# Dilated attention heads: the row sums' inverses are applied to the outputs instead of to the probabilities

## The diff under test

In the dilated heads the probabilities are turned as the exponential leaves them. GpSimd multiplies the identity by the column of inverses of each head (a diagonal), TensorE multiplies a matrix of ones with the diagonal, which lays the inverses along the 64 rows of the head, ScalarE copies the result of four steps to SBUF, and VectorE multiplies the finished outputs by it. The scaled values, their squares and their low parts are then made from SBUF. The turning of the values moves for the near heads from the first of the four steps to the last, since a PSUM bank is shared. The ring of the first loads has 8 semaphores instead of 12.

```diff
--- before.py
+++ after.py
@@ -47,7 +47,7 @@
 SLAB = KT * P
 RING = 3
 MOD_SLABS = DEPTH * 6 * KT
-MOD_RING = 12
+MOD_RING = 8
 MOD_GROUP = 4
 MOD0 = 16
 MOD0_GROUPS = MOD0 // MOD_GROUP
@@ -288,6 +288,8 @@
     s2 = sb("s2", [P, 2, TX], WRAW_O + RAW3[2] * SLAB * 4)
     p2 = sb("p2", [P, 6, TX], SCR)
     rkept = sb("rkept", [P, TX], SCR + 10240)
+    dg = sb("dg", [P, 8, P], HLO_O)
+    rb = sb("rb", [P, TX], HLO_O + 4096)
 
 
     below = sb("below", [P, P], headones_o)
@@ -499,6 +501,12 @@
     T_LAG, O_LAG = 2, 4
     PAIRS2 = 2 * NH2
     UNIT2 = TX // 2
+    FAR = 4
+    FAR_PAIRS = 4 * FAR
+    def scaled_nth(t):
+        return STEPS2 // 2 + t // 2 + 1 - FAR_PAIRS
     def output_shares(L):
 
 
@@ -695,10 +703,24 @@
                             pool.drain()
                     m.then_inc(sem("osum_ready"), 1)
 
-                for p in range(4, 8):
+                def negated(p):
                     pool.wait_ge(sem("tab_in", p % 2), 64 * (p // 2 + 1))
                     for h in (2 * p, 2 * p + 1):
                         pool.tensor_scalar(table(h), table(h), -1.0, None, ALU.mult).then_inc(sem("near_ready"), 1)
+                for s in range(FAR_PAIRS):
+                    pool.wait_ge(sem("inv_ready"), STEPS2 // 2 + s + 1)
+                    if s >= 4:
+                        pool.wait_ge(sem("rb_done"), s - 3)
+                    for g in range(2):
+                        t = 2 * s + g
+                        m = pool.tensor_scalar(dg[:, t % 8, :], ident[:, :], stat[:, t % 4, 2:3], None, ALU.mult)
+                    m.then_inc(sem("diag_ready"), 1)
+                    if s == 12:
+                        negated(4)
+                for p in range(4, 8):
+                    if p > 4:
+                        negated(p)
                     if p == 6:
                         output_squares(0)
                 output_squares(1)
@@ -1291,10 +1313,12 @@
 
         def turn(t):
 
-            if t % 2:
-                pe.wait_ge(sem("p_scaled"), STEPS2 // 2 + t // 2 + 1)
+            if t // 2 < FAR_PAIRS:
+                pe.wait_ge(sem("exp_done"), STEPS2 + t + 1)
+            elif t % 2:
+                pe.wait_ge(sem("p_scaled"), scaled_nth(t))
             else:
-                pe.wait_ge(sem("p_ready"), STEPS2 // 2 + t // 2 + 1)
+                pe.wait_ge(sem("p_ready"), scaled_nth(t))
             if t >= 2:
                 bank = 4 + t % 2
                 pe.wait_ge(sem(PT_TAKEN[bank]), TURNED2[bank] + t // 2)
@@ -1325,16 +1349,28 @@
             if a == 1:
                 m.then_inc(sem("o_ready"), 1)
 
+        def spread_inverse(s):
+            if s % 4 == 0 and s >= 4:
+                pe.wait_ge(sem("rb_taken"), s // 4)
+            pe.wait_ge(sem("diag_ready"), s + 1)
+            for g in range(2):
+                m = pe.matmul(ps[64 * g:64 * g + 64, 5, s % 4 * P:s % 4 * P + P], ones[:, 0:64], dg[:, (2 * s + g) % 8, :],
+                              start=True, stop=True)
+            m.then_inc(sem("rb_done"), 1)
         for i in range(PAIRS2 + O_LAG):
             if i < PAIRS2:
                 p, q = i // 4, i % 4
                 if i:
                     pe.wait_ge(sem("min_ready"), STEPS2 + 2 * i)
                 scores(p, q)
-                if q == 0:
+                if q == (0 if p < FAR else 3):
+                    if p == FAR:
+                        pe.wait_ge(sem("rb_taken"), FAR)
                     if p:
                         pe.wait_ge(sem("vt2_ready"), p)
-                    if i == 28:
+                    if i == 31:
                         output_sums(0)
                     v = px2[:, 12 * (p // 4) + 8 + p % 4, :]
                     for tt in range(len(NEAR_V) if p >= 4 else 4):
@@ -1346,6 +1382,8 @@
                     turn(2 * (i - T_LAG) + g)
             if i >= O_LAG:
                 outputs((i - O_LAG) // 2, i % 2)
+            if T_LAG <= i < FAR_PAIRS + T_LAG:
+                spread_inverse(i - T_LAG)
 
         O0 = B2_SLAB + IN2_T
 
@@ -1956,27 +1994,34 @@
                     nk = keys2(i // 4)
                     act.activation(p2[:, t % 6, 0:nk], s2[:, t % 2, 0:nk], ACT.Exp, bias=stat[:, t % 4, 0:1], scale=-1.0,
                                    accum_out=stat[:, t % 4, 1:2]).then_inc(sem("exp_done"), 1)
-            if 1 <= i <= PAIRS2:
+            if FAR_PAIRS < i <= PAIRS2:
                 t = 2 * i - 1
                 act.wait_ge(sem("inv_ready"), STEPS2 // 2 + i)
                 nk = keys2((i - 1) // 4)
                 act.activation(p2[:, t % 6, 0:nk], p2[:, t % 6, 0:nk], ACT.Copy, scale=stat[:, t % 4, 2:3])\
                    .then_inc(sem("p_scaled"), 1)
-            if i >= 7 and i % 4 == 3:
+            if i % 4 == 2 and 6 <= i < FAR_PAIRS + 6:
+                act.wait_ge(sem("rb_done"), i - 2)
+                act.activation(rb[:, :], ps[:, 5, :], ACT.Copy).then_inc(sem("rb_taken"), 1)
+            if i % 4 == 0 and 8 <= i < FAR_PAIRS + 8:
+                tl = (i - 8) // 4
+                act.wait_ge(sem("ofull_ready"), tl + 1)
+                act.activation(out_hi(tl), out_full(tl), ACT.Copy, scale=vec[:, V2_OUT + tl:V2_OUT + tl + 1])\
+                   .then_inc(sem("ohi_ready"), 1)
+            if i % 4 == 1 and 9 <= i < FAR_PAIRS + 9:
+                tl = (i - 9) // 4
+                act.activation(out_sq(0, tl), out_full(tl), ACT.Square).then_inc(sem("osq_ready"), 1)
+            if i >= FAR_PAIRS + 7 and i % 4 == 3:
                 tl = (i - 7) // 4
                 act.wait_ge(sem("o_ready"), UNITS2 + 2 * tl + 2)
-                dst, src = out_hi(tl), ps[:, 6 + tl % 2, :]
-                if tl >= 4:
-                    dst, src = by_columns(dst), columns(src)
-                    act.activation(by_columns(out_full(tl)), src, ACT.Copy, scale=vec[:, V2_OUT + tl:V2_OUT + tl + 1])
-                act.activation(dst, src, ACT.Copy, scale=vec[:, V2_OUT + tl:V2_OUT + tl + 1])\
+                src = columns(ps[:, 6 + tl % 2, :])
+                act.activation(by_columns(out_full(tl)), src, ACT.Copy, scale=vec[:, V2_OUT + tl:V2_OUT + tl + 1])
+                act.activation(by_columns(out_hi(tl)), src, ACT.Copy, scale=vec[:, V2_OUT + tl:V2_OUT + tl + 1])\
                    .then_inc(sem("ohi_ready"), 1)
-            if i >= 8 and i % 4 == 0:
+            if i >= FAR_PAIRS + 8 and i % 4 == 0:
                 tl = (i - 8) // 4
-                dst, src = out_sq(tl // 4, tl % 4), ps[:, 6 + tl % 2, :]
-                if tl >= 4:
-                    dst, src = by_columns(dst), columns(src)
-                act.activation(dst, src, ACT.Square).then_inc(sem("osq_ready"), 1)
+                act.activation(by_columns(out_sq(tl // 4, tl % 4)), columns(ps[:, 6 + tl % 2, :]), ACT.Square)\
+                   .then_inc(sem("osq_ready"), 1)
         act.wait_ge(sem("osum_used"), 2)
         act.activation(ss[:, 0, 0:8], ps[:, 5, SUMS:SUMS + 8], ACT.Sqrt, bias=eps_c, scale=1.0 / 512).then_inc(sem("ostd_ready"), 1)
         act.dma_start(wgr[:, :, :], dram["wgr"]).then_inc(sem("router_in"), 16)
@@ -2580,7 +2625,7 @@
                 dve.tensor_tensor(out_lo(tl), out_full(tl), out_hi(tl).bitcast(F32), ALU.subtract)\
                    .then_inc(sem("attn_out"), 1)
                 return
-            dve.scalar_tensor_tensor(out_lo(tl), ps[:, 6 + tl % 2, :], vec[:, V2_OUT + tl:V2_OUT + tl + 1],
+            dve.scalar_tensor_tensor(out_lo(tl), out_full(tl), vec[:, V2_OUT + tl:V2_OUT + tl + 1],
                                      out_hi(tl).bitcast(F32), ALU.mult, ALU.subtract).then_inc(sem("attn_out"), 1)
 
         dve.wait_ge(lo_split, O2_SLAB + 3)
@@ -2604,19 +2649,29 @@
                     dve.tensor_tensor_reduce(s2[:, g, 0:nk], ps[:, g, 0:nk], table(2 * p + g)[:, o:o + nk], 1.0, 3e38,
                                              ALU.add, ALU.min, stat[:, t % 4, 0:1]).then_inc(sem("min_ready"), 1)
             if 1 <= i <= PAIRS2:
+                if 3 <= i <= FAR_PAIRS + 2:
+                    dve.wait_ge(sem("diag_ready"), i - 2)
                 inverse(2 * i - 2)
                 inverse(2 * i - 1).then_inc(sem("inv_ready"), 1)
-                dve.drain()
+                if i > FAR_PAIRS:
+                    dve.drain()
             if i >= T_LAG:
                 turned_in(i - T_LAG)
-            if 1 <= i <= PAIRS2:
+            if i % 4 == 0 and 8 <= i < FAR_PAIRS + 8:
+                tl = (i - 8) // 4
+                dve.wait_ge(sem("o_ready"), UNITS2 + 2 * tl + 2)
+                dve.wait_ge(sem("rb_taken"), tl + 1)
+                dve.tensor_tensor(out_full(tl), ps[:, 6 + tl % 2, :], rb[:, :], ALU.mult).then_inc(sem("ofull_ready"), 1)
+            if FAR_PAIRS < i <= PAIRS2:
                 t = 2 * i - 2
                 nk = keys2((i - 1) // 4)
                 dve.tensor_scalar(p2[:, t % 6, 0:nk], p2[:, t % 6, 0:nk], stat[:, t % 4, 2:3], None, ALU.mult)\
                    .then_inc(sem("p_ready"), 1)
-            if i >= 9 and q == 1:
```

(5 more changed lines are left out.)

## What the kernel has to compute

```python
def dilated_window_attention(q, k, v, slopes, window, dilation):
    ...
    s = jnp.einsum('bhrnqd,bhrnkd->bhrnqk', qb, kb).astype(jnp.float32) * (HEAD_DIM ** -0.5)
    s = s - slopes[None, :, None, None, None, None] * dist
    s = jnp.where(valid, s, NEG_INF)
    mx = jnp.max(s, axis=-1, keepdims=True)
    p = jnp.exp(s - mx)
    den = jnp.sum(p, axis=-1)
    o = jnp.einsum('bhrnqk,bhrnkd->bhrnqd', p, vb.astype(jnp.float32)) / den[..., None]
...
def second_block(...):
    ...
        y_dil = dilated_mixture_attention(p_dil[0], p_dil[1], p_dil[2], slopes)
        y_na = neighbourhood_attention(p_na[0], p_na[1], p_na[2], rpb[layer])
        y_dil = rms_norm(y_dil.transpose(0, 2, 1, 3).reshape(B, S, WIDTH_DIL), g_out_dil[layer])
        y_na = rms_norm(y_na.transpose(0, 2, 1, 3).reshape(B, S, WIDTH_NA), g_out_na[layer])
        h = h + jnp.concatenate([y_dil, y_na], axis=-1) @ w_out[layer]
```

## Baseline

| what | number |
|---|---|
| median of three runs | 2300.84 us |
| time of the profiled execution | 2299.62 us |
| its span | 2297.8 us |
| busy over the span: TensorE, VectorE, ScalarE, GpSimd | 94%, 63%, 44%, 27% |
| dilated steps, 1863.2 to 1912.2 us: TensorE, VectorE, ScalarE, GpSimd busy | 44.92, 41.37, 40.57, 5.72 us |
| near steps, 1912.2 to 1960.4 us: the same | 42.08, 35.25, 38.38, 22.04 us |

### Its profile

One profiled execution on the slowest core, in us unless ns is written; L12 is line 12 of the kernel. 1 busy time (PEld: TensorE's weight loads), 2 busy tenths in 40 slices (PEclk: granted clock), 3 DMA queues, 4 the chain that ended last, 5 costly groups with the idle time before them and its releaser, 6 DMA issues.

```text
span 2297.8 us, 30761 instructions
## 1 busy us (share of the span) xinstructions
PE 2166.6 (94%) x11712; PEld 1731.9 (75%) x11712; DVE 1443.4 (63%) x2662; ACT 1019.8 (44%) x1545; POOL 624.1 (27%) x298
## 2 busy tenths in 40 slices
PE   5998999899999999989999989999989999989997
PEld 3776668688888888867667768888867866778886
DVE  5576852578863897756676355325443257379998
ACT  5324843442311224225366354324333258358886
POOL 1320012222332223232400334444453424210001
PEclk9999999799999999989999989999989999999999
DMA  7521123123333233322410213332322322369996
GB/s 267 178 88 46 38 83 111 42 92 111 124 119 97 97 113 116 120 74 87 143 50 1 64 56 97 96 101 92 101 74 91 97 71 75 123 234 409 365 369 262
DMA packets 81278, 285.74 MB, mean 124 GB/s; under 512 B 10681, under 2 KB 12650, under 8 KB 80300
## 3 DMA queue, kind: packets, MB, share of 16 engines
q1 hardware_dynamic: 72880, 258.64, 32.8%
q0 software_dynamic: 3392, 14.28, 1.6%
q10 hardware_dynamic: 4860, 10.86, 1.4%
HBM read 277.96 MB, written 9.48 MB: 125 GB/s over the span
## 4 chain that ended last, share of the span: by engine, by line
PE 74%; DVE 13%; ACT 4%; POOL 2%; issue 2%; DMA 2%; DVEq 2%; SPq 1%; ACTq 0%; POOLq 0%
PE ps L742 32%; PE ps L811 13%; PE ps L1496 5%; DVE ps L2478 4%; PE ps L1514 3%; PE ps L1106 2%; PE ps L787 2%; PE ps L1122 2%; PE ps L1359 2%; PE ps L1055 2%; DMA wraw<-in_w_all 1%; POOL x L667 1%; PE ps L1163 1%; DVE mlo L2776 1%; PE ps L870 1%
## 5 line engine op out<-in xcount | busy, mean ns | idle before, releaser
L661 POOL TENSOR_TENSOR wlo<-wraw,whi 128x1024 fp32r<-128x1024 f32 x208 | 504.5, 2427 | 1074.1 <-ACT whi L1537 1074.0
L742 PE MATMUL ps<-hhi,whi 128*128 128x512 f32 x1616 | 586.5, 363 | 6.7 <-POOL wlo L661 5.7
L742 PE MATMUL ps<-hlo,whi 128*128 128x512 f32 x1616 | 580.1, 359 | 0.0
L742 PE MATMUL ps<-hhi,wlo 128*128 128x512 f32 x1616 | 577.2, 357 | 0.0
L1537 ACT ACTIVATE whi<-wraw 128x1024 fp32r<-128x1024 f32 x208 | 219.6, 1056 | 413.4 <-DMA wraw<-in_w_all 161.5
L742 PEld LDWEIGHTS ps<-hhi,whi 128*128 128x128 f32 x1616 | 304.5, 188 | 76.5 <-issue 26.9
L742 PEld LDWEIGHTS ps<-hhi,wlo 128*128 128x128 f32 x1616 | 303.6, 188 | 47.2
L742 PEld LDWEIGHTS ps<-hlo,whi 128*128 128x128 f32 x1616 | 304.5, 188 | 45.1 <-issue 1.0
L2478 DVE CUSTOM_DVE_ANT_0 ps<-wraw,crow,mod 128x256 f32<-128x256 f32 x384 | 230.8, 662 | 15.0 <-issue 5.0
L2776 DVE TENSOR_TENSOR mlo<-mraw,mhi 128x1024 fp32r<-128x1024 f32 x168 | 198.8, 1221 | 6.8 <-ACT mhi L2011 6.0
L811 PE MATMUL ps<-alo,whi 128*128 128x512 f32 (+1 forms) x528 | 188.0, 356 | 0.0
(11 more groups left out here) (379 smaller groups left out, 3490.2 us busy)
## 6 DMA issues: line engine op xcount, KB each, us to landing
wraw<-in_w_all SPq DMA_DIRECT2D x288, 512.0 KB, 3.6
mraw<-in_w_moe SPq DMA_DIRECT2D x168, 512.0 KB, 6.2
mraw_b<-in_w_mod SPq DMA_DIRECT2D x10, 512.0 KB, 15.5
slot_rows<-in_slot_rows ACTq DMA_DIRECT2D x1, 3612.0 KB, 18.1
xs<-slot_rows POOLq DMA_DIRECT2D x7, 516.0 KB, 7.0
mraw_a<-in_w_mod SPq DMA_DIRECT2D x6, 512.0 KB, 11.4
x<-in_xT SPq DMA_DIRECT2D x2, 1024.0 KB, 7.9
fl<-in_four ACTq DMA_DIRECT2D x2, 1024.0 KB, 5.7
```

What stands on the lines that cost most here:

```text
L661: pool.tensor_tensor(wlo[:, slot, :], wraw[:, AT_W[n] % RING, :], whi[:, slot, :].bitcast(F32), ALU.subtract).then_inc(lo_split, 1)
L742: m = pe.matmul(ps[:, bank + b, 0:w], a, r[:, c0:c0 + w], start=k == 0 and q == 0, stop=k == KT - 1 and q == 2)
```

## Measured

About level: a run takes 0.23% more time than it did.

With the change the kernel takes 2307.27 us (median of 11 runs), the kernel before 2302.35 us on the same chips: 4.9 us more, ratio 1.0023 with a 95% interval of 1.0013 to 1.0032. A small loss, but clear of the noise.

A forecast was written before the change was run, and what follows sets the result against it. The prediction took TensorE to bound the dilated heads; its terms, +4.4 - 0.6 - 0.4 + 0.5, came to about +4 us, taken as +2.5. It forecast 2303.0 us, range 2296.0 to 2310.0.

The forecast's parts named there:

- TensorE bounds, so the removed VectorE and ScalarE passes bring little: Dilated heads: TensorE runs without a gap, so removing 487 ns of VectorE and 624 ns of ScalarE per pair saves little.
- the products cost 4.4 us: Dilated heads: two added fp32 products per pair take 0.28 us of TensorE, 4.4 us for sixteen pairs.
- so both engines drop below TensorE: Dilated heads: with only one ScalarE copy and one VectorE product back per four pairs, both engines fall below TensorE.
- 0.6 us won while the first pairs fill the pipeline: Start of the dilated heads: a turn no longer waits for ScalarE's scaling, about 0.6 us saved.
- the 0.4 us for the later steps: Later dilated steps: a shorter wait wins only about 0.1 us per four pairs, 0.4 us in the sum.
- 0.5 us lost in the near steps: Last near heads: their value turns come later than before, 0.5 us lost.
- the GpSimd diagonals and the ring of first loads cost nothing that can be seen: Diagonals fit GpSimd's idle time in the dilated heads; the shorter ring keeps its load order and should cost nothing.
- The cut from 4 to 2.5: Whole kernel: the summed loss of about 4 us was lowered to 2.5, as a few new products may slip into gaps.

## Looking back

### Why the time rose, and which steps of the prediction held

**The main cause** is that TensorE, which bounds most of the dilated steps, got more to do and waited for ScalarE's copy of the spread inverses. The stretch of the dilated scores, from the first minimum to the release of the next table, went from 48.91 to 53.89 us, as much as the timed 4.9 us (ratio 1.0023). Three waits for that copy cost 4.0 us of it: with the copy moved to the head of ScalarE's step the stretch fell to 49.92 us. The new products cost 0.21 us per step, about 2.8 us for the 13 steps whose products stand ahead of the last score: with ten of these left out as well the stretch fell by a further 2.12 us, to 47.80. Against that about 1.8 us came back, which is the remainder (53.89 - 48.91 = 4.0 + 2.8 - 1.8); the scaling passes and a drain of VectorE left these steps together, and no run takes one out alone.

That waits and products together are the loss is also shown by the times: with the copy early and three quarters of the products gone the timed ratio was 0.9996 (0.9986 to 1.0005), against 1.0023 (1.0013 to 1.0032). How the loss divides between the two rests on single profiles. The times would give the copy's place 1.8 us and the products left out 4.4 by the ratios, and cannot settle the first.

**Right for most steps: TensorE bounds, so the removed VectorE and ScalarE passes bring little.** An ordinary step lasts 2.93 us without the products and 3.15 with them, and TensorE's groups follow each other without a gap in both. The last four steps are an exception, told below. VectorE's busy time in the dilated stretch fell from 41.37 to 35.84 us and ScalarE's from 40.57 to 33.49, and the stretch became longer.

**Right in kind, too large in size: the products cost 4.4 us.** They were put at 0.28 us each step for sixteen steps, from the near heads' products. They measured 0.21 to 0.22, and only thirteen steps' products run before the last dilated score, whose minimum releases the next table: 2.8 us in the traces. The Trainium skill, TensorEngine Tiling (Array Packing), Key Properties, says that different tiles can load weights and multiply in parallel. The two products of a step write the two halves of the output rows, and the trace does not contradict it: four records with a median of 273 ns pass in 0.22 us. No run here had one product alone, so tiles side by side and plain pipelining are not told apart.

**Wrong: the copy was counted as load only.** The step that failed is the one that says that one ScalarE copy and one VectorE product per four pairs come back, "so both engines drop below TensorE". Their load did drop, but the copy frees the PSUM bank into which the next step's products go. There is one bank for four steps, and ScalarE had the copy behind two exponentials that themselves wait for that step's scores. The change's timeline, 1886 to 1892.5 us (start us, us, engine, line, operation; idle time before in brackets), shows it:

```profile
1886.37 0.39 PE L1358 MATMUL ps<-dg,ones 128*64 128x128 f32 x4
...
1888.77 0.71 ACT L1995 ACTIVATE p<-s,stat 128x512 f32<-128x512 f32 x1
...
1889.47 0.71 ACT L1995 ACTIVATE p<-s,stat 128x512 f32<-128x512 f32 x1
...
1890.18 0.58 ACT L2005 ACTIVATE rb<-ps 128x512 f32<-128x512 f32 x1
...
1890.81 0.44 PE L1358 MATMUL ps<-dg,ones 128*64 128x128 f32 x4 [1.12 <-ACT rb L2005]
```

What the copy reads was done at about 1886.8 us, yet it began at 1890.18, and TensorE stood idle for 1.12 us. Three such waits, 1.3 us each in the distance of the value turns (14.37 against 13.04), are the largest term of the sum by the traces, and the prediction had none for them. The Trainium skill, Trainium Architecture — The Big Picture, section Inside one NeuronCore, says that each engine has its own instruction stream and meets the others through semaphores only; the trace agrees, as a 0.58 us copy with its input ready stood 3.4 us in ScalarE's stream.

**About right: 0.6 us won while the first pairs fill the pipeline.** The wait that was named, a turn of probabilities held by ScalarE's scaling, lies in step 4, between the turn of the values and the first products with the values. TensorE's timeline before the change (L1342 turns the values, L1302 probabilities, L1323 makes the products), then after it (L1378, L1347):

```profile
1875.10 0.66 PE L1342 MATMUL ps<-ident,px 128*128 128x128 f32 x4
...
1876.52 0.66 PE L1302 MATMUL ps<-ident,p 128*128 128x128 f32 x4 [0.32 <-ACT p L1963]
1877.10 1.08 PE L1323 MATMUL ps<-pt,vt 128*64 128x256 f32 x8
```

```profile
1880.85 0.66 PE L1378 MATMUL ps<-ident,px 128*128 128x128 f32 x4
...
1882.31 1.08 PE L1347 MATMUL ps<-pt,vt 128*64 128x256 f32 x8
```

The way from the one to the other took 2.00 us before and takes 1.46 now, 0.54 less; in the profile of the kernel before with only the shorter ring it took 1.75, so 0.3 to 0.5 us is what the traces show. Ahead of step 4 nothing was won: without any new products there, TensorE reached the turn of the values after 11.83 us, and before the change after 11.85.

**Too small: the 0.4 us for the later steps.** They were forecast at 0.1 us per four pairs, as only TensorE was taken to bound. In the last four steps the kernel before is held by VectorE, whose chain runs over a scaling pass (L2615), a drain and the last two minima (L2604):

```profile
1909.16 0.46 DVE p L2615
1909.62 0.21 issue
1909.84 1.08 DVEq L2609
1910.92 0.60 DVE s L2604
1911.52 0.60 DVE s L2604
```

These steps took 11.95 us before and 11.18 with the copy early and one step's products left, so about 1 us came back there, and 0.2 in the four steps before (12.40 with one step's products, 12.40 before without any). That the removed scaling made it is argued from this chain; no run shows it alone.

**Left open: 0.5 us lost in the near steps.** The kernel before and the same kernel with only the shorter ring have the same near instructions and took 49.9 and 51.3 us there in single profiles; the change took 50.1, so nothing can be read from that part.

**Right: the GpSimd diagonals and the ring of first loads cost nothing that can be seen.** Two diagonals take 1.18 us of a 3.15 us step, and with the ring of 8 alone the kernel took 2303.9 us against 2303.32, ratio 1.0000 (0.9990 to 1.0009). Only with ScalarE's copy moved to the head of its step did a product wait 1.4 us for a diagonal, and that was behind the release of the next table.

In all, the terms came to about 4 us of loss, 2.5 was forecast and 4.9 measured, inside the range. The cut from 4 to 2.5 counted on products that slip into gaps, and the trace with fewer products shows that they do not. That the terms came near the measured time is partly luck: by the traces the products were put 1.6 us too high and the gains 0.8 too low, and the missing 4.0 us of waits for the copy more than made up for both.

### What to carry to other kernels

When work moves from one engine to a second to relieve it, ask first which engine the step is waiting for: here two lighter engines were bought with 0.21 us per step on the one that bounds. For each new buffer of one PSUM bank, follow the copy that frees it through its engine's instruction order, and put it ahead of everything that waits for the current step; by the traces its place cost 4.0 us here, though the copy itself lasts 0.6. With it moved the kernel was still slower than before (ratio 1.0015), as the products remained. And compare the stretch in which the change acts before the whole: single profiles of kernels that time alike differed by 3.4 us before the changed part was reached.

### What the runs showed of the hardware that was not expected

A wait cost more than the idle time that the trace records: with three waits of 1.12 us the dilated scores took 3.97 us longer than with the copy moved, 1.3 us each. The products behind such a wait stood 0.44 us in the chain against 0.22 in flowing steps, and 1.12 + 0.22 makes the 1.3.
